# Both memory-key projections ahead of the own rows, and memory attention by request group, in an eight-core encoder layer step

## The chip, the cores and the metric

The program runs on all eight cores of one Trainium2 chip. Every core reads the same weights and works on its own slice of the tokens; nothing is exchanged between cores. The metric is the device time of the slowest core in microseconds (us). Before the change the median of three runs is 1076.32 us (1075.03 to 1077.01). The rows below are of core 4, the slowest of the profiled execution.

## The reference, cut to what matters

One layer of a streaming encoder for two request groups that share weights: a prompt group of 256 tokens and a sample group of 64. The part that the change touches is the memory projection, its norm and the cross-attention of branch C:

```python
mkv = rmsnorm(mem_prompt, g_mem[l]) @ w_mem_kv[l]        # 256 x 2048 @ 2048 x 2048
mk_p, mv_p = halves of mkv, each (1, 256, 4, 256)        # prompt group's memory
...
def mem_attend(cq, mem_k, mem_v):                        # 4 heads x 256
    s = jnp.einsum('bthd,bmhd->bhtm', cq, mem_k) * (C_DH ** -0.5)
    p = jax.nn.softmax(s, axis=-1)
    return jnp.einsum('bhtm,bmhd->bthd', p, mem_v)
...
branch_c = mem_attend(cq, mem_k, mem_v)   # prompt: mk_p, mv_p; sample: cache_mem_k, cache_mem_v
```

Around it stand, for both groups, the input projection of the normed rows (queries, keys, values and gates of three branches), an mLSTM branch A, a sparse attention branch B, the branch and output projections, and a feed-forward block with a short convolution. All weights are float32.

## The kernel before, in words

**Units.** The weights are cut into 588 units of 128 x 1024 floats (512 KB; some smaller), read in one fixed order. Each goes through four hands: SyncE (SP) issues its transfer as soon as the ring slot that it takes is free (ten slots at first, more once activations have died); ScalarE (ACT) rounds it into `w_hi` (L860); VectorE (DVE) writes the rest, `w_lo` (L1099), in the place of the raw weights; TensorE (PE) multiplies both parts (L532). `w_hi` has five slots, and the splits of unit u stand in the engines' programs four units ahead (LEAD = 4).

**Jobs.** A run of units that fills PSUM banks is a job. Own rows (44 rows of this core, 34 of the prompt and 10 of the sample group, stored as high and low parts, so 88) take one bank and four matmuls of 512 columns in a unit. `mem_k` takes two banks and 24 matmuls of 256 columns in a unit, `mem_v` two banks and 12 matmuls of 512 columns. Token jobs (`ak`, `av`, `mk`, `mv`) take three banks. There are four banks for all jobs; `job_list` writes the order and `mixed` lays wide units between own ones. Before the change: `mem_k` 0 in units 0 to 7 (banks 2, 3), `cq` 0 from unit 8, `mem_k` 1 in units 11 to 25 (banks 2, 3 again), `cq` 1 from 23, `mem_v` 0 in 27 to 39, `iq` from 40, `mem_v` 1 in 42 to 55, `aq` 0 in 56 to 63, `aq` 1 and `ak` with `g` 10 up to unit 87.

**Steps.** `schedule` hangs every other step behind a unit number; each engine does at unit u its share of unit u (PE) or u + 4 (ACT, DVE) and then the steps put there, in the order of its own program. So an engine that waits in a step holds its later splits. `sums` and `rms` make the reciprocal roots: 0 for the own rows, 1 and 2 for the memory rows (a column and a row form), behind units 5, 6 and 7. `own_parts` (L1117 to L1124) makes the own rows' parts, behind unit 2. `evict` of `mem_k` (L1197) multiplies the two banks by the row form on DVE and waits for the job's last unit. `turn` transposes evicted own rows, with the two parts added, and must wait for GpSimd (POOL) where positions are rotated (`aq`, `iq`).

**Memory attention before.** Four heads one after another: `c_scores` multiplies 44 query columns with the head's keys of both groups (512 columns) in one go and adds a mask that is -1e30 where row and keys are of different groups; softmax over 512 columns; `c_turn` transposes the probabilities in four tiles; `c_values` takes 8 matmuls of 128 columns of weights by 44. The steps of the heads are 3 units apart, the heads stand behind units 41 to 74, and `caches` (six loads of branch B on POOL's queue) behind unit 77.

## Time and profile before

| | |
|---|---|
| median of 3 runs | 1076.32 us |
| the profiled execution's own time | 1076.71 us |
| its span, first to last instruction, core 4 | 1074.9 us |
| spans of the eight cores | 1067.9 to 1074.9 us |
| granted TensorE clock, mean by core | 0.950 to 0.957 |
| PE / DVE / ACT / POOL busy | 931.0 / 862.9 / 742.5 / 49.8 us |
| HBM traffic | 316.48 MB read, 4.42 MB written, 299 GB/s |

The execution spends 1.8 us outside the span. Busy times are of one engine each and overlap. A matmul row's time is its latency, and successive matmuls overlap, so their cost is read from the distance between starts. The granted clock is the share of full speed that TensorE was given: 1.00 is 2.4 GHz, and a value between 0.5 and 1 in a window is a mixture of the two levels 1.2 and 2.4 GHz. The DMA share is the mean busy share of the core's 16 DMA engines.

### The profile page before, as it was taken

The page shows a single profiled execution, that of the slowest core. Times are in us where ns is not written, and L with a number is a line of the kernel's source. Part 1 is how long each engine was busy: PE and PEld are TensorE (multiplying, and loading weights), DVE is VectorE, ACT ScalarE, POOL GpSimd, SP SyncE. Part 2 cuts the span into 40 slices and gives each one's busy share as a digit, 9 for nine tenths or more (in the row PEclk, how much of TensorE's full clock was granted, in tenths as well). Part 3 has the DMA queues.
Part 4 walks back from the last instruction along what each step waited for, and adds up shares of the span by engine and source line. Part 5 has one row for each costly group of instructions (what it writes and reads, how often), then busy time and mean ns, then how long its engine had stood idle before and what let it go on. Part 6 is the DMA issues. An engine that isn't in the chain of part 4 may idle for free.

```text
span 1074.9 us, 12742 instructions; the slowest of 8 cores (1067.9 to 1074.9 us)
## 1 busy us (share of the span) xinstructions
PE 931.0 (87%) x4391; PEld 646.8 (60%) x4391; DVE 862.9 (80%) x1119; ACT 742.5 (69%) x977; POOL 49.8 (5%) x81
## 2 busy tenths in 40 slices
PE   5799998999998999999999987778878778778776
PEld 5697765876666677777776654444445445444443
DVE  4967876676996777778789988989888888888776
ACT  4646665687656666667668767878878788766674
POOL 0200012250000000200000000000000000000000
PEclk9889998999998999999999998989989998999999
DMA  9989988997997989699999999999999999999993
GB/s 264 305 242 333 261 228 250 264 313 235 285 309 223 265 282 314 204 300 327 331 333 327 337 335 316 332 338 324 344 325 334 331 327 341 326 336 334 325 335 139
DMA packets 88999, 321.74 MB, mean 299 GB/s; under 512 B 10407, under 2 KB 10611, under 8 KB 88424
## 3 DMA queue, kind: packets, MB, share of 16 engines
q1 hardware_dynamic: 86488, 312.69, 91.0%
q0 software_dynamic: 2448, 8.25, 2.5%
q8 instruction: 35, 0.57, 0.2%
q14 instruction: 28, 0.23, 0.1%
HBM read 316.48 MB, written 4.42 MB: 299 GB/s over the span
## 4 chain that ended last, share of the span: by engine, by line
PE 44%; DMA 26%; DVE 19%; ACT 7%; issue 3%; SPq 1%; ACTq 0%; DVEq 0%
PE bank L532 43%; DMA w_raw<-in_w 23%; DVE w_lo L1099 9%; ACT w_hi L860 4%; DMA w_raw_late<-in_w 2%; ACT conv L965 1%; DVE conv L1260 1%; DVE conv L1254 1%; DVE w_lo_more L1099 1%; PE bank L535 1%; DVE score L1349 1%; DVE w_lo_late L1099 1%; DVE top L1347 1%; SPq L499 0%; SPq L492 0%
## 5 line engine op out<-in xcount | busy, mean ns | idle before, releaser
L1099 DVE TENSOR_TENSOR w_lo<-w_raw,w_hi 128x1024 fp32r<-128x1024 f32 (+1 forms) x449 | 534.6, 1222 | 125.2 <-ACT w_hi L860 121.3
L860 ACT CAST w_hi<-w_raw 128x1024 fp32r<-128x1024 f32 (+1 forms) x449 | 456.3, 1043 | 155.4 <-PE bank L532 81.3
L532 PE MATMUL bank<-w_hi,h_parts 128*88 128x512 f32 x352 | 158.1, 449 | 57.5 <-DVE w_lo L1099 26.3
L532 PE MATMUL bank<-w_hi,x_own_parts 128*88 128x512 f32 x336 | 138.2, 411 | 5.0 <-DVE w_lo L1099 4.7
L532 PE MATMUL bank<-w_lo,x_own_parts 128*88 128x512 f32 x336 | 135.4, 403 | 0.0
L532 PEld LDWEIGHTS bank<-w_hi,h_parts 128*88 128x88 f32 x352 | 59.6, 169 | 119.1 <-DVE w_lo L1099 43.3
L1099 DVE TENSOR_TENSOR w_lo_more<-w_raw_more,w_hi 128x1024 fp32r<-128x1024 f32 x83 | 99.1, 1221 | 19.1 <-ACT w_hi L860 18.7
L860 ACT CAST w_hi<-w_raw_more 128x1024 fp32r<-128x1024 f32 x83 | 85.3, 1047 | 27.0 <-DMA w_raw_more<-in_w 25.4
L532 PE MATMUL bank<-w_hi,y_parts 128*84 128x512 f32 x176 | 77.4, 440 | 24.5 <-DVE w_lo L1099 15.1
L1099 DVE TENSOR_TENSOR w_lo_late<-w_raw_late,w_hi 128x1024 fp32r<-128x1024 f32 x56 | 67.1, 1222 | 13.6 <-ACT w_hi L860 13.2
L532 PE MATMUL bank<-w_lo,h_parts 128*88 128x512 f32 x180 | 76.2, 423 | 0.0
L532 PE MATMUL bank<-w_hi,x_hi 128*128 128x512 f32 (+2 forms) x192 | 71.5, 372 | 3.2 <-DVE w_lo L1099 2.9
L532 PEld LDWEIGHTS bank<-w_hi,x_own_parts 128*88 128x88 f32 x336 | 53.3, 159 | 30.2 <-DVE w_lo L1099 7.7
L860 ACT CAST w_hi<-w_raw_late 128x1024 fp32r<-128x1024 f32 x56 | 57.8, 1046 | 18.3 <-DMA w_raw_late<-in_w 16.7
L532 PE MATMUL bank<-w_hi,x_lo 128*128 128x512 f32 (+2 forms) x192 | 69.6, 362 | 0.0
L532 PE MATMUL bank<-w_lo,x_hi 128*128 128x512 f32 (+2 forms) x192 | 69.5, 362 | 0.0
L532 PEld LDWEIGHTS bank<-w_lo,x_own_parts 128*88 128x88 f32 x336 | 53.5, 159 | 22.2 <-issue 1.6
L532 PEld LDWEIGHTS bank<-w_hi,y_parts 128*84 128x84 f32 x176 | 28.1, 160 | 63.5 <-DVE w_lo L1099 31.4
L532 PE MATMUL bank<-mem_hi,w_hi 128*128 128x256 f32 x128 | 40.5, 316 | 16.8 <-DVE w_lo L1099 13.0
L532 PEld LDWEIGHTS bank<-consts,out_tokens 88*128 88x128 f32 x296 | 38.8, 195 | 12.5 <-ACT out_tokens L909 7.7
L532 PE MATMUL bank<-w_lo,y_parts 128*84 128x512 f32 x110 | 45.9, 418 | 0.0
L532 PEld LDWEIGHTS bank<-w_hi,x_hi 128*128 128x128 f32 x192 | 36.4, 190 | 13.6 <-DVE w_lo L1099 5.6
(334 smaller groups left out, 1463.6 us busy)
## 6 DMA issues: line engine op xcount, KB each, us to landing
w_raw<-in_w SPq DMA_DIRECT2D x441, 512.0 KB, 9.5
w_raw_more<-in_w SPq DMA_DIRECT2D x83, 512.0 KB, 15.7
w_raw_late<-in_w SPq DMA_DIRECT2D x56, 512.0 KB, 15.8
w_raw<-in_w SPq DMA_DIRECT2D x8, 344.0 KB, 8.1
mem_raw<-in_memT SPq DMA_DIRECT2D x4, 512.0 KB, 11.4
x_raw<-in_xT SPq DMA_DIRECT2D x2, 1024.0 KB, 10.1
mem_kT<-in_cache_mem_kT POOLq DMA_DIRECT2D x1, 1024.0 KB, 13.0
cache_mem_v<-in_cache_mem_v POOLq DMA_DIRECT2D x1, 1024.0 KB, 16.0
```

The lines of the kernel that those rows point to most:

```text
L532: return pe.matmul(out, lhsT, rhs, start=first, stop=last)
L535: return pe.transpose(out, in_, ident[0:in_.shape[0], 0:in_.shape[0]])
L860: act.copy(whi[:, u % NH, 0:FLOATS[u]], raw_of(u)).then_inc(s.w_hi, 1)
L965: act.activation(cb[:, j.i % 2, f, :], in_[:, f, HALO:R], ACT.Identity, bias=ccols[:, 3, k:k + 1], scale=ccols[:, 2, k:k + 1])
L1099: dve.tensor_tensor(lo_of(u), raw_of(u), f32(whi[:, u % NH, 0:FLOATS[u]]), ALU.subtract).then_inc(s.w_lo, 1)
L1254: own_.did(dve.scalar_tensor_tensor(c[:, f, :], u[:, f, 1:R - 1], ccols[:, 1, k0 + f:k0 + f + 1], c[:, f, :], ALU.mult, ALU.add))
L1260: last = dve.scalar_tensor_tensor(c[:, f, :], u[:, f, 0:R - 2], ccols[:, 0, k0 + f:k0 + f + 1], c[:, f, :], ALU.mult, ALU.add)
L1347: own_.did(dve.max(top8[0:H2, :], score[0:H2, :]))
L1349: own_.did(dve.match_replace(score[0:H2, :], top8[0:H2, :], score[0:H2, :], TAKEN))
```

## The change

**Order.** Both `mem_k` jobs come first: job 0 in units 0 to 7 on banks 2 and 3, job 1 in units 8 to 15 on banks 0 and 1. `cq` 0 is in units 16 to 26 (bank 0), `mem_v` 0 in 20 to 36, `cq` 1 in 29 to 40 (bank 1), `mem_v` 1 in 39 to 55, `iq` in 43 to 54. From unit 56 on the order of units is what it was.

**Norm steps.** The row form for the keys is made first, behind unit 7; the own rows' root behind unit 12 and the column form behind unit 14. `own_parts` moves from unit 2 to 9, the last `mem_squares` from 4 to 5. `evict` of `mem_k` 1 now stands behind unit 15 (before: 25), and the first own unit, 16, takes bank 0, which that step has to empty.

**Transfers on SP's queue.** The two halves of the token activations (1.25 MB each) are issued after units 14 and 22 (before: 22 and 30), the first of them with a wait for the memory squares; the own activations after unit 8 (before: 3), the constants after 5 (before: 6).

**Memory attention.** Three groups in the place of four heads: group 0 is the sample rows of all four heads (32 apart, 106 rows), groups 1 and 2 the prompt rows of two heads each (64 apart, 98 rows). Each scores only its own 256 keys, without the mask and its table; exp is taken straight from PSUM with the scale; normalising moves from the 512 probabilities to the values; `c_values` gives rows and a new step `c_back` transposes them. The steps are 2 units apart, behind units 44 to 66; `sums` 3, `rms` 3 and `caches` stand behind 68 (before: 77).

**Later steps.** `turn` and `take` of `aq` and `iq` are 4 units behind their job (before: 3), those of the branch jobs 3 (before: 2). `keys` is at unit 99 (98), `index` and `select` 2 units later each, the attention of branch B 4 units later, the decay steps 4 and `k_turn`, `a_scores` and `k_weights` 5.

```diff
-X_AT = (22, 22+8)
+X_AT = (14, 22)
...
-    order = ([k[0]] * k[0].length + mixed([*cq, *iq], k[1:] + v, START) + mixed(aq[0:1], [])
+    order = ([k[0]] * k[0].length + [k[1]] * k[1].length + mixed([*cq, *iq], v, START) + mixed(aq[0:1], [])
...
-        j.banks = list(range(4 - j.width, 4))
+        j.banks = [0, 1] if j.name == "mem_k" and j.i == 1 else list(range(4 - j.width, 4))
...
-    for n, t in enumerate((0, 1, 3, 4)):
+    for n, t in enumerate((0, 1, 3, 5)):
         put(t, ("mem_squares", n))
-    put(2, ("own_parts", 0))
-    for n in range(3):
-        put(5 + n, ("sums", n), ("rms", n))
+    put(k0.last, ("sums", 0), ("rms", 0))
+    put(k0.last + 2, ("own_parts", 0))
+    put(k0.last + 5, ("sums", 1), ("rms", 1))
+    put(k0.last + 7, ("sums", 2), ("rms", 2))
     for n in range(4):
-        put(job("mem_v", 0).first + 5 * n, ("x_squares", n))
-        put(job("mem_v", 0).first + 6 + 5 * n, ("x_gain", n))
+        put(job("mem_v", 0).first + 6 + 4 * n, ("x_squares", n))
+        put(job("mem_v", 0).first + 9 + 4 * n, ("x_gain", n))
...
-            late = 3 if j.name in ("aq", "iq") else 2 if j.name[0:2]=="br" else 2 if j.name=="out" else 2 if j.name=="up" else 2 if j.name=="down" and j.i<3 else 2
+            late = 4 if j.name in ("aq", "iq") else 3 if j.name in INPUTS else 2
...
-    end = chain(job("mem_v", 0).last + 2, heads[0] + heads[1], 3)
-    end = chain(max(job("mem_v", 1).last + 2, end), heads[2] + heads[3], 3)
+    end = job("cq", 1).last + 4
+    for n in range(CG):
+        if n:
+            end = max(end, job("mem_v", n - 1).last + 2)
+        end = chain(end, [[("c_scores", n)], [("c_turn", n)], [("c_values", n)], [("c_back", n)]], 2)
...
-                if j == 3:
+                if j == 8:
                     sp.dma_start(xo[:, :, :].rearrange("p k t -> p (k t)"), a["x_own"]).then_inc(s.x_in, 16)
...
-                for d in range(2):
-                    last = mm(M[0][0:R, :], cqT[:, 2 * h + d, :], kmT[:, 2 * h + d, :], d == 0, d == 1)
+                q, w = cqT[:, :, :].rearrange("p h t -> p (h t)"), C_STEP[n]
                 for d in range(2):
+                    for e, h in enumerate(C_HEADS_OF[n]):
+                        at, first = (2 * h + d) * R + (0 if n else RP), w * e
+                        cols = w if h < C_HEADS_OF[n][-1] else RP if n else RS
+                        last = mm(M[0][first:first + cols, 0:NMEM], q[:, at:at + cols],
+                                  kmT[:, 2 * h + d, 0 if n else NMEM:NMEM if n else 2 * NMEM], d == 0, d == 1)
...
-                    for t in range(4):
-                        last = mm(M[2][:, d * R:d * R + R], (vm if t < 2 else vc)[:, t % 2, c], cpT[:, t, :], t == 0, t == 3)
+                for t in range(2):
+                    for e, h in enumerate(C_HEADS_OF[n]):
+                        cols = w if h < C_HEADS_OF[n][-1] else RP if n else RS
+                        last = mm(M[2][w * e:w * e + cols, 0:256], cpT[:, t, w * e:w * e + cols], v[:, t, h * 256:h * 256 + 256], t == 0, t == 1)
...
+            def c_back(n):
...
+                m = C_ROWS[n]
                 for d in range(2):
+                    last = turn_(M[1][:, (2 + d) * P:(2 + d) * P + m], crow[0:m, d * P:d * P + P])
+                last.then_inc(s.c_backed, 1)
...
-            def c_scores(h):
-                act.wait_ge(s.c_max, h + 1)
-                act.activation(cp[0:R, :], cp[0:R, :], ACT.Exp, bias=cstat[0:R, 1:2], accum_out=cstat[0:R, 2:3]).then_inc(s.c_exp, 1)
...
+                act.activation(cp[0:m, :], M[0][0:m, 0:NMEM], ACT.Exp, bias=cstat[0:m, 1:2], scale=1.0 / 16, accum_out=cstat[0:m, 2:3])\
+                   .then_inc(s.c_exp, 1)
```

## Rows read from the trace of the kernel before

**Rows 1.** The page's chain that ended last: shares of the span by engine.

```profile
PE 44%; DMA 26%; DVE 19%; ACT 7%; issue 3%; SPq 1%; ACTq 0%; DVEq 0%
```

**Rows 2.** Windows: length; busy PE, PEld, DVE, ACT, POOL; granted clock, DMA share, GB/s.

```profile
35.00:60.00 25.00, 18.88 (x94) 17.26 (x95) 21.09 (x36) 12.18 (x16) 0.00 (x0) 0.73 0.80 268
...
89.00:153.00 64.00, 64.00 (x287) 48.11 (x286) 51.69 (x61) 40.10 (x51) 2.21 (x3) 1.00 0.90 270
153.00:169.00 16.00, 13.36 (x63) 8.62 (x62) 12.47 (x18) 12.07 (x20) 1.96 (x4) 0.90 0.97 265
169.00:200.00 31.00, 29.67 (x152) 22.67 (x151) 20.46 (x26) 17.71 (x27) 10.01 (x13) 0.89 0.83 242
200.00:455.00 255.00, 242.32 (x1253) 182.08 (x1252) 201.03 (x233) 166.29 (x234) 25.72 (x42) 0.99 0.89 272
455.00:551.00 96.00, 95.71 (x451) 72.99 (x450) 73.31 (x65) 68.42 (x76) 0.00 (x0) 1.00 0.97 316
551.00:1050.00 499.00, 403.68 (x1689) 241.48 (x1688) 430.03 (x621) 381.69 (x504) 2.77 (x5) 0.93 1.00 332
```

**Rows 3.** Timeline of PE, waits in units 5 to 66: start, time, instruction, [idle before].

```profile
35.99 0.31 PE L532 MATMUL bank<-consts,own_square_sum 128*88 128x1 f32 x2 [2.84 <-DVE own_square_sum L1124]
...
42.06 0.27 PE L532 MATMUL bank<-consts,mem_square_sum 128*128 128x1 f32 x1 [1.30 <-DVEq L1141]
...
54.16 0.55 PE L532 MATMUL bank<-mem_hi,w_hi 128*128 128x256 f32 x1 [3.83 <-DVE mem_kT L1197]
...
166.22 0.33 PE L535 MATMUL bank<-consts,c_probs 44*128 44x44 f32 x1 [2.64 <-DVE c_probs L1291]
...
178.24 0.28 PE L532 MATMUL bank<-consts,out_tokens 88*128 88x44 f32 x1 [1.33 <-issue]
```

**Rows 4.** Timeline of PE: neighbours in a mem_k unit and in an own unit.

```profile
20.04 0.28 PE L532 MATMUL bank<-mem_hi,w_hi 128*128 128x256 f32 x1
...
20.16 0.28 PE L532 MATMUL bank<-mem_lo,w_hi 128*128 128x256 f32 x1
...
117.05 0.39 PE L532 MATMUL bank<-w_hi,x_own_parts 128*88 128x512 f32 x1
117.28 0.39 PE L532 MATMUL bank<-w_lo,x_own_parts 128*88 128x512 f32 x1
```

**Rows 5.** PE: group of the scores; timeline, start of head 0's values and of what follows.

```profile
L532 PE MATMUL bank<-mem_kT,c_qT 128*44 128x512 f32 x16 | 7.9, 614 | 0.0
...
131.53 0.54 PE L532 MATMUL bank<-c_probsT,mem_v 128*128 128x44 f32 x4
...
133.24 0.48 PE L532 MATMUL bank<-w_hi,mem_hi 128*128 128x512 f32 x1
```

**Rows 6.** Timeline of PE: column halves in turn (44 columns), whole width (128 columns).

```profile
553.41 0.86 PE L532 MATMUL bank<-v_tokens,decays 128*44 128x129 f32 x12 [0.21 <-DVE v_tokens L1191]
554.07 0.42 PE L532 MATMUL bank<-C_state_T,q_inter 128*44 128x129 f32 x4
...
596.49 1.11 PE L532 MATMUL bank<-v_tokens,k_tokens 128*128 128x129 f32 x6
```

**Rows 7.** Timeline of DVE behind unit 7: root, eviction of mem_k, and four splits.

```profile
49.49 1.75 DVE L1169 RECIPROCAL mem_row_rms<-mem_row_rms 128x256 f32<-128x256 f32 x1 [0.48 <-ACT mem_row_rms L893]
...
52.77 1.29 DVE L1197 TENSOR_TENSOR mem_kT<-bank,mem_row_rms 128x512 f32<-128x512 f32 x2
53.98 4.62 DVE L1099 TENSOR_TENSOR w_lo<-w_raw,w_hi 128x1024 fp32r<-128x1024 f32 x4
```

**Rows 8.** Groups of DVE, 100 to 165 us: the token activations and the attention.

```profile
L1159 DVE TENSOR_TENSOR x_lo<-x_raw,x_hi 128x1024 fp32r<-128x1024 f32 x2 | 2.4, 1222 | 0.5 <-ACT x_sample_parts L888 0.5
...
L1298 DVE SCALAR_TENSOR_TENSOR c_probs<-bank,c_mask 44x512 f32<-44x512 f32 x3 | 2.0, 678 | 1.9 <-issue 1.9
```

**Rows 9.** Timeline of PE: waits in units 98 and 142.

```profile
241.83 0.61 PE L535 MATMUL bank<-consts,ak_and_small 128*128 128x128 f32 x3 [1.69 <-DVE index_weights L1326]
...
327.01 0.60 PE L535 MATMUL bank<-consts,q_probs 88*128 88x88 f32 x5 [1.63 <-DVE q_probs L1291]
```

More of the change, by code:

```diff
@@ L223, in schedule @@
     put(u + 4, ("gate_scan", 0))
-    u = chain(u + 8, [[("index_key", 0)], [("keys", 0), ("keys", 1)]], 1)
+    u = chain(u + 8, [[("index_key", 0)], [("keys", 0), ("keys", 1)]], 2)
     u = chain(u + 1, [[("index", n)] for n in range(4)], 2)
@@ L228, in schedule @@
         put(u + 3 * n, ("select", n))
-    u = chain(u + 3 * rounds, [[(step, g)] for g in range(4) for step in ("q_scores", "q_turn", "q_values")], 4)
+    u = chain(u + 3 * rounds + 2, [[(step, g)] for g in range(4) for step in ("q_scores", "q_turn", "q_values")], 4)
     u = chain(u, [[("row_cols", 0)], [("own_rows", 0)], [("decays", 0)]], 3)
-    u = chain(max(u, job("mk", 1).last + 2, job("mq", 1).last + 3), [[("k_turn", h), ("k_turn", h + 1)] for h in range(0, MH, 2)], 1)
+    u = chain(max(u + 1, job("mk", 1).last + 2, job("mq", 1).last + 3), [[("k_turn", h), ("k_turn", h + 1)] for h in range(0, MH, 2)], 1)
     u = chain(u, [[("a_scores", n)] for n in range(3)], 1)
@@ L471, in lo_of, with c_parts @@
             return part_of(u, wlo, wlo_x, wlo_a)
+        C_HEADS_OF, C_STEP = (range(4), (0, 1), (2, 3)), (32, 64, 64)
+        C_ROWS = (3 * 32 + RS, 64 + RP, 64 + RP)
+        def c_parts(n):
+            back = M[1][:, 2 * P:4 * P]
+            if n == 0:
+                in_ = back.rearrange("p (d h c) -> p h d c", d=2, h=4)[:, :, :, 0:RS]
+                hi, lo = (bst[2][:, :, c:c + RS].rearrange("p (h d) c -> p h d c", h=4) for c in (RP, R + RP))
+            else:
+                in_ = back.rearrange("p (d e c) -> p e d c", d=2, e=2)[:, :, :, 0:RP]
+                tiles = slice(4 * (n - 1), 4 * n)
+                hi, lo = (bst[2][:, tiles, c:c + RP].rearrange("p (e d) c -> p e d c", e=2) for c in (0, R))
+            return hi, lo, in_
         def row_block(j, t=2):
@@ new lines, in c_turn, with c_values @@
+            def c_turn(n):
+                pe.wait_ge(s.c_exp, n + 1)
+                if n:
+                    pe.wait_ge(s.c_pT, n)
+                m = C_ROWS[n]
+                for t in range(2):
+                    last = turn_(M[1][:, t * P:t * P + m], cp[0:m, t * P:t * P + P])
+                last.then_inc(s.c_turned, 1)
+            def c_values(n):
+                pe.wait_ge(s.c_pT, n + 1)
+                if n:
+                    pe.wait_ge(s.c_rows, n)
+                    pe.wait_ge(s.ctx_out, job("mem_v", n - 1).n + 1)
+                v, w = vm if n else vc, C_STEP[n]
+                for t in range(2):
+                    for e, h in enumerate(C_HEADS_OF[n]):
+                        cols = w if h < C_HEADS_OF[n][-1] else RP if n else RS
+                        last = mm(M[2][w * e:w * e + cols, 0:256], cpT[:, t, w * e:w * e + cols], v[:, t, h * 256:h * 256 + 256], t == 0, t == 1)
+                last.then_inc(s.c_valued, 1)
@@ L834, in a_state @@
                 mm(M[b][:, P + 1:2 * P + 2], kt[0:TS, 2, k], vt[0:TS, 2, h, 0:P + 1]).then_inc(s.state_psum, 1)
-            stages = {"sums": sums, "z_sums": z_sums, "turn": turn, "c_scores": c_scores, "c_turn": c_turn, "c_values": c_values,
+            stages = {"sums": sums, "z_sums": z_sums, "turn": turn, "c_back": c_back, "c_scores": c_scores, "c_turn": c_turn, "c_values": c_values,
                       "gate_rows": gate_rows, "index_key": index_key, "keys": keys, "index": index, "q_scores": q_scores,
```

143 lines of the change are left out of this document (77 added, 66 removed).

## The prediction

> **What bounds the kernel now.** I read the chain first: PE holds 44% of the span and DMA 26% [rows 1], so the bound changes hands on the way. The windows show where [rows 2]. From 551 us on the DMA engines are busy all the time (share 1.00, 332 GB/s) while PE has gaps: that stretch is paced by the weights. Between 455 and 551 us both are full (PE 95.7 of 96 us, DMA 0.97). Before 455 us it is PE and the steps around it: PE is busy 242 of 255 us from 200 on and 64 of 64 from 89 to 153, and DMA is at 0.80 to 0.97. A slot of the ring is freed by PE's use of it, so in the early part an earlier PE means earlier transfers, and the later part, a stream at its full rate, starts that much sooner and ends that much sooner. Time gained before 455 us should reach the end whole, as long as DMA has idle time to give: (1 - 0.80) x 25 + (1 - 0.90) x 64 + (1 - 0.97) x 16 + (1 - 0.83) x 31 + (1 - 0.89) x 255 = 5.0 + 6.4 + 0.5 + 5.3 + 28.1 = 45 us of idle DMA [rows 2].
>
> Then I looked for PE's lost time in those first 455 us. It has three kinds. **Waits**: three in the norm and key stage (2.84, 1.30, 3.83 us, all for DVE), one for probabilities (2.64), one for a rotation on POOL (1.33) [rows 3]. **Clock**: after the first three PE is granted 0.73 on average over 35 to 60 us, and 0.90 and 0.89 in 153 to 200 [rows 2]. **Work**: a mem_k unit is 24 matmuls 0.12 us apart, 2.9 us; an own unit four at 0.23, 0.92 us [rows 4]; a mem_v unit, 12 of 512 columns at the same distance, 2.8 us; and the attention of branch C, below.
>
> **The change part by part**, against the profiled execution: span 1074.9 us, own time 1076.7, 0.4 above the median of the runs.
>
> *Key stage, units 0 to 16.* The amount of work up to unit 55 is the same before and after (16 mem_k, 16 mem_v, 24 own units), and unit 55 ends at about 153 us; only stalls differ. What goes: unit 8, an own unit of 0.92 us, stood behind three sums, and unit 11 took again the banks that DVE had to empty after a chain of root, reciprocal (1.75) and eviction (1.29) [rows 7]. Removed are the waits, 2.84 + 1.30 + 3.83 = 8.0 us [rows 3], and the lower clock behind them, (1 - 0.73) x 25 = 6.7 us [rows 2], 14.7 together.
>
> What comes instead. Behind unit 7 DVE does the same chain of about 5.5 us (48.6 to 54.0 before [rows 7]), but now units 8 to 11 (4 x 2.9 = 11.5 us) are split already and feed PE: covered with about 3 us to spare; without that cover it would cost the old 3.8 us again. `own_parts`, five DVE steps of 4 us that ended at 36 us with the first wait [rows 3], sits in front of the split of unit 14, with 2 to 3 us to spare by the same count. Between unit 12 and 15 come two short roots of 1.4 us each, covered by units of 2.9. New is the wait of own unit 16 for the eviction of `mem_k` 1, which can't begin before unit 15 is done: 1.29 us [rows 7] and a signal, 1.5 us, with nothing to hide it (bounds 1.3, the row, to 3.8, what the same kind of wait was [rows 3]). The lower clock cost 6.7 us for 8.0 of waits, so I add as much again and a little, 2 us (0 to 3.8). Sum: 14.7 - 1.5 - 2 = 11 us, bounds 7 to 13.4.
>
> *Transfers.* The token activations (2.6 MB) move from about 61 and 77 us to about 40 and 55, and SP holds the weights behind them until the memory squares are summed, at about 39 us; units 15 and later are queued behind that wait. In 35 to 60 us DMA moved 268 GB/s at a share of 0.80 [rows 2], so 5 us stood free; 2.6 MB at 332 GB/s are 8 us. Up to unit 19 that makes 10.5 MB of weights, 2.1 of memory, 2.7 of caches and tables, 0.6 of own rows and constants and 1.3 of x: 17.2 MB, at some 300 GB/s landed at about 60 us and needed at 66; unit 26 in the same way at 75, needed at 78. I cost it at 0; if that cover of 3 to 6 us is not there, up to 3 us. The mask's table of 90 KB goes, 0.3 us of DMA, nothing.
>
> *Attention, work of PE.* Before, scores are 16 passes of 512 columns, 7.9 us [rows 5], and values 1.71 us a head, 6.8 us [rows 5]. After, scores are 8 + 4 + 4 multiplications of 256 columns, two passes each: 32 x 256 columns, as many as 16 x 512, and the values as many again, where 44-column passes stood. Taken one after another that is 7.9 + 7.9 against 14.7, a loss of 1.1 us. But successive ones write different column parts of the array. The row for this is branch A: with 44 columns in alternate halves, 12 passes of 129 columns start within 0.66 us (553.41 to 554.07), 0.055 us apart, where six of the whole width take 1.11 us with their latency, 0.11 apart within a run [rows 6]. So alternating halves go two at a time. Groups 1 and 2 are exactly that form, and group 0, four parts of 32 columns, at least that. Two at a time: 15.8 / 2 = 7.9 us, a gain of 6.8. Group 0 four at a time would give 2 more. Transposes: 16 small ones become 12 longer ones, about equal. I take 7 us, bounds -1.1 to 9.
>
> The Trainium skill, "TensorEngine Tiling (Array Packing)", section Tiling Modes, says that changing the tiling mode drains the TensorE, which speaks against this: six stages enter and leave such a mode. Priced by the latency of a 129-column pass here, about 0.27 us an entry or exit, that would be 3 us back, of which the old 44-column scores already paid a part; by it the forecast would be 1057. The row for branch A shows one entry wait of 0.21 us.
>
> *Attention, waits.* In units 56 to 63 eight own units need 8 x 0.92 = 7.4 us of PE but 8 x 1.15 = 9.2 of DVE (four splits in 4.62 [rows 7]), plus four times the token low parts (1.22 and 0.4 [rows 8]), 6.5 us, plus the attention's own: before, mask, maximum and normalising over 512 columns (0.68 [rows 8], 0.68, 0.48), now one maximum over 256. DVE is the bound there (12.5 of 16 us busy [rows 2], the rest is waiting on ScalarE), and DVE only loses some 2.5 us. So of PE's smaller work 2 us are lost in this stretch. Of the waits of 2.64 and 1.33 us [rows 3] I take half, 2.0: the probabilities' chain is shorter, but its steps stand 2 units apart instead of 3; the rotation has one unit more (0.92 us) for a wait of 1.33. Of the lower clock in 153 to 200 us, (1 - 0.90) x 16 + (1 - 0.89) x 31 = 5.0 us, I take half, 2.5. Sum: -2 + 2.0 + 2.5 = 2.5, bounds -1 to 9.
>
> *Caches and stores on POOL's queue.* Six loads of 0.8 MB move from unit 77 to 68, 2.4 us of DMA nearer to the stores of 2 MB behind unit 55; the rotation of `aq` 1 is queued behind them, and its `turn` has a unit more. DMA is at 0.97 in 153 to 169 and 0.83 after [rows 2]. Cost 0, at most 2.4.
>
> *Later steps.* `keys` one unit later meets the wait of 1.69 us, a changed phase of `q_turn` that of 1.63 [rows 9]. Half of the 3.3 taken: 1.5 us, bounds -3 (DVE, 201 of 255 us busy, meets its splits at worse places) to 3.3. The end of branch A hangs on `mv` 1 in unit 263, far behind the moved steps, so nothing there moves.
>
> **Sum.** 11 + 7 + 2.5 + 1.5 = 22 us. 1076.7 - 22 = 1054.7, against the median 1054.5. The bounds added up are 2 to 35; they will not all fall on one side.
>
> **The rivals.**
> (a) *Packing does nothing, DVE takes over.* The scores and values run one after another (-1.1 in place of 7), and DVE, whose busy time up to unit 77 hardly shrinks, holds the splits: gain 11 + 1 = 12 to 14 us, 1063. For it: DVE 51.7 of 64 us in 89 to 153 [rows 2]. Against it: [rows 6].
> (b) *The gain is taken back by transfers before 551 us.* DMA has 45 us to give, but in bursts it is full; if the stretch 455 to 551 (0.97, 316 GB/s) was already paced by weights, nothing is lost, since it only starts earlier; if the early x transfers leave units late, 3 to 8 us go: 1060 to 1062 with all else as forecast.
> (c) *More goes well.* Group 0 four at a time, both waits and all the lower clock: 22 + 2 + 2 + 2.5 + 2 = 30, 1046.
> (d) *Not what it says.* The banks come free as late as before, because DVE's longer list in units 8 to 15 is late by more than its 3 us of cover: the old waits return at units 12 to 16 (8 us and 6.7 of clock) and only attention and phases are left, 8 to 11 us, 1067.
> (e) *Slower.* The clock. From unit 16 on PE's wide work is cut by own units and waits. If after the wait at unit 16 PE stays at the lower level, each us of its work takes two; PE has some 100 us of work from there to unit 77, and from 22 us of it at the lower level the whole gain is gone. With 35 us, 1088. For it: three waits gave 0.73 over 25 us, 13.5 us at the lower level [rows 2]. Against it: 1.00 from 89 to 153 us with the same kind of work.
>
> **How the numbers follow.** Forecast 0.58, (a) 0.15, (b) 0.07, (c) 0.08, (d) 0.06, (e) 0.04, and 0.02 for no net change. The likeliest gives 1054.5. The forecast's own spread is 1050 to 1060; (c) reaches 1046, (a) 1063; with 1047 to 1065 no more than 2 in 10 is left out ((d), (e), no change, half of (c)). A difference within 0.2%, 2 us, can't be told from none. Faster: 0.58 + 0.15 + 0.07 + 0.08 + 0.06 = 0.94, less a little for the sum of small misses: 0.92. Same 0.03, slower 0.05.
>
> **What would show it.** Key stage: PE without a gap over 0.5 us from unit 0 to 15, one gap of 1.3 to 2 us before the first own unit at about 63 us, granted clock above 0.9 in 35 to 60 us, unit 55 done at about 139 us. Attention: score passes of 256 columns about 0.11 us apart, not 0.21; a stage below 1 us. Unit 77 done at about 180 us, not 200. Tail: DMA share 1.00 from about 530 us on and as long as before. I would be wrong if PE has new gaps at units 12 to 16 or 60 to 64, if its clock falls for more than 5 us after unit 16, or if the stretch from 200 us on grows.

## The result, and the profile after

The kernel after the change takes 1060.40 us (median of four, 1059.24 to 1061.42) beside 1076.66 us for the kernel before on the same chip: ratio 0.9851, with an interval of 0.9836 to 0.9867. That is 16 us faster, inside the range, 6 us short of the forecast of 1054.5. The profiled execution took 1059.73 us; its slowest core is core 1, with a span of 1057.9 us, and the eight spans run from 1050.7 to 1057.9. The rows below are of core 1. Here and below the ratios leave disturbed runs out and the medians don't; where the two tell different stories, both are named.

The page's chain that ended last, by engine; it answers to [rows 1]:

```profile
PE 45%; DMA 24%; DVE 21%; ACT 6%; issue 3%; SPq 0%; ACTq 0%; DVEq 0%
```

Most of the windows of [rows 2] again, with 60 to 89 us added (length; busy PE, PEld, DVE, ACT, POOL; granted clock, DMA share, GB/s):

```profile
35.00:60.00 25.00, 25.00 (x210) 24.95 (x209) 18.78 (x24) 8.64 (x10) 0.00 (x0) 1.00 1.00 328
60.00:89.00 29.00, 24.27 (x105) 18.44 (x105) 20.69 (x28) 17.35 (x21) 0.00 (x0) 0.88 0.97 305
...
153.00:169.00 16.00, 8.69 (x46) 5.59 (x44) 13.32 (x17) 10.62 (x18) 6.62 (x4) 0.99 0.98 310
169.00:200.00 31.00, 30.65 (x153) 27.18 (x154) 17.59 (x22) 17.76 (x22) 6.62 (x11) 0.84 0.86 271
200.00:455.00 255.00, 249.13 (x1248) 183.90 (x1247) 201.34 (x230) 167.95 (x234) 25.15 (x40) 0.97 0.82 270
...
551.00:1050.00 499.00, 404.62 (x1637) 240.40 (x1635) 431.50 (x607) 383.26 (x504) 2.76 (x5) 0.93 0.99 328
```

The windows are at the same clock times in both kernels, while the work has moved forward by up to 17 us, so a row here holds somewhat later work than its partner in [rows 2]. What can be read all the same: 35 to 60 us is now without a gap and at the full clock (it was 18.88 us of 25 at 0.73), and it has become a stretch in which DMA is full, 1.00. The loss has moved to 60 to 89 us (PE 24.27 of 29, clock 0.88). In 153 to 169 us PE is busy for only 8.69 of 16 us. From 200 to 455 us PE is busier than before, but its clock fell from 0.99 to 0.97. From 551 us on it is the same stream at DMA's full rate as before.

To see where time was won, the ends of units say more than windows. An end is that of PE's last matmul in a unit, taken as the median of the eight cores, in us from the start of the span:

| end of unit | 7 | 27 | 41 | 55 | 77 | 98 | 230 | 586 |
|---|---|---|---|---|---|---|---|---|
| before | 45.6 | 90.8 | 117.3 | 151.6 | 197.1 | 236.8 | 496.0 | 1060.2 |
| after | 37.1 | 84.4 | 110.6 | 139.5 | 184.7 | 223.2 | 478.5 | 1043.6 |
| gained | 8.5 | 6.4 | 6.7 | 12.1 | 12.4 | 13.6 | 17.5 | 16.6 |

Not every point is fair, because the order of the units changed. At unit 7 own parts and sums that stood ahead of it stand behind it now. Up to unit 41 the kernel after has multiplied ten `mem_v` units and 16 own ones, the kernel before eight and 18; with 2.8 and 0.92 us a unit that is 3.8 us more work done, against which only the turn of `cq` 1 (behind unit 39 before, 42 now) stands, so the 6.7 us there are too few. At unit 55 the counts are the same (16 `mem_k`, 16 `mem_v`, 24 own), and so they are at 77, 98 and 230.

Between those points PE's time can be taken apart: waits are the gaps between its instructions, clock is one minus the granted share, summed over the stretch, and work is what is left. Gains of the kernel after, as means of the eight cores, in us:

| units | gained | waits | clock | work |
|---|---|---|---|---|
| 0 to 55 | 11.3 | 4.6 | 3.8 | 2.9 |
| 55 to 98 | 2.5 | -3.0 | -0.9 | 6.3 |
| 98 to 198 | 15.1 | 8.7 | 4.7 | 1.7 |
| 198 to 230 | -11.5 | -2.6 | -6.0 | -2.9 |
| 230 to 586 | -0.4 | -0.4 | -0.4 | 0.4 |

The 2.9 us of work up to unit 55 are the attention's: two stages of scores, one of values and two of transposes stand ahead of it in both kernels. So the key stage gained 4.6 + 3.8 = 8.4 us, the attention 2.9 + 2.5 = 5.4, the later steps 15.1 - 11.5 = 3.6, and the rest lost 0.4. The work that moves from one side of unit 198 to the other is steps of branch A.

PE's waits of the first 455 us, in the timeline (start, time, instruction, [idle before <-releaser]):

```profile
67.22 0.73 PE L553 MATMUL bank<-w_hi,x_own_parts 128*88 128x512 f32 x1 [4.73 <-DVE mem_kT L1254]
...
108.04 0.47 PE L553 MATMUL bank<-w_hi,mem_hi 128*128 128x512 f32 x1 [1.29 <-DVE w_lo L1156]
...
156.41 0.39 PE L556 MATMUL bank<-consts,c_probs 98*128 98x98 f32 x2 [3.00 <-ACT c_probs L1040]
159.48 1.08 PE L553 MATMUL bank<-mem_v,c_probsT 128*64 128x256 f32 x8 [0.83 <-ACT c_probsT L1048]
162.27 0.42 PE L553 MATMUL bank<-w_hi,x_hi 128*128 128x344 f32 x1 [0.63 <-ACT out_tokens L954]
169.35 1.91 PE L553 MATMUL bank<-consts,out_tokens 88*128 88x44 f32 x8 [3.20 <-issue]
...
416.76 0.46 PE L553 MATMUL bank<-w_hi,branch_parts 128*88 128x512 f32 x1 [2.63 <-ACT out_tokens L954]
```

Three places stand out. The first own unit, 16, waits 4.73 us for the eviction of `mem_k` 1 (1.9 to 4.7 over the cores, 3.1 in the mean), not 1.5, and a wait of 1.29 us for a split stands before unit 39 on every core. Around units 63 to 68 there are four waits of 7.7 us together where before there were 2.64 + 1.33 [rows 3]. And unit 199, the first of the branch projections, waits 2.63 us for the eviction of `mo` 1, a wait that the kernel before did not have. The clock shows what each is worth:

```profile
170.00:180.00 10.00, 10.00 (x38) 9.01 (x39) 3.10 (x8) 4.40 (x7) 3.56 (x6) 0.56 0.67 218
...
410.00:420.00 10.00, 7.37 (x33) 5.82 (x31) 6.78 (x11) 5.69 (x10) 0.00 (x0) 0.89 0.69 259
420.00:430.00 10.00, 10.00 (x30) 5.41 (x29) 3.71 (x4) 5.37 (x9) 0.00 (x0) 0.50 0.44 146
430.00:440.00 10.00, 10.00 (x44) 7.92 (x44) 2.62 (x2) 4.11 (x6) 2.23 (x2) 0.76 0.30 101
```

After the wait at 414 to 416.8 us PE is without a gap and yet at 1.2 GHz until about 435 us: 0.50 for ten us and 0.76 for the next. The work of those 20 us would have taken 0.50 x 10 + 0.76 x 10 = 12.6 at the full clock, so on this core the wait of 2.6 us costs 1.1 + 5.0 + 2.4 = 8.5 us more of clock; the mean of the eight cores is 6.0 (the table above). DMA falls to a share of 0.30 meanwhile, as ring slots come free at half the rate.

### The profile page after: what moved, and what is told of

It is laid out like the page before. It is cut to its first block, busy times and chain, and to the rows that moved or that the text cites. A ratio compares the mean times of both kernels' runs of the same rounds, so it can differ in the third digit from the quotient of the medians.

```text
span 1057.9 us, 12689 instructions; the slowest of 8 cores (1050.7 to 1057.9 us)
## 1 busy us (share of the span) xinstructions
PE 923.0 (87%) x4371; PEld 641.4 (61%) x4371; DVE 854.5 (81%) x1107; ACT 740.9 (70%) x976; POOL 51.9 (5%) x80
## 4 chain that ended last, share of the span: by engine, by line
PE 45%; DMA 24%; DVE 21%; ACT 6%; issue 3%; SPq 0%; ACTq 0%; DVEq 0%
PE bank L553 44%; DMA w_raw<-in_w 18%; DVE w_lo L1156 11%; DMA w_raw_more<-in_w 4%; ACT w_hi L901 3%; DVE w_lo_more L1156 2%; DMA w_raw_late<-in_w 1%; ACT conv L1006 1%; PE bank L556 1%; DVE conv L1317 1%; DVE score L1411 1%; DVE conv L1311 1%; DMA mem_raw<-in_memT 1%; DVE top L1409 1%; DVE score L1399 0%
## 5 line engine op out<-in xcount | busy, mean ns | idle before, releaser
L553 PE MATMUL bank<-mem_hi,w_hi 128*128 128x256 f32 x128 | 37.9, 296 | 12.6 <-DVE w_lo L1156 12.6
L553 PEld LDWEIGHTS bank<-consts,out_tokens 88*128 88x128 f32 x296 | 41.0, 202 | 9.8 <-issue 3.6
L553 PE MATMUL bank<-w_lo,y_parts 128*84 128x512 f32 x110 | 45.6, 415 | 0.0
L553 PEld LDWEIGHTS bank<-w_hi,x_hi 128*128 128x128 f32 x192 | 37.2, 194 | 12.6 <-DVE w_lo L1156 3.4
## 6 DMA issues: line engine op xcount, KB each, us to landing
x_raw<-in_xT SPq DMA_DIRECT2D x2, 1024.0 KB, 12.1
```

Source lines behind the costliest of these rows:

```text
L553: return pe.matmul(out, lhsT, rhs, start=first, stop=last)
```

## The experiments

**The change in three parts.** Each of the first three kernels makes one part of the change in the kernel before; the fourth is the kernel after without the later steps.

`e1_order`, the order alone, the four heads of the attention as before:

```diff
+X_AT = (14, 22)
+    order = ([k[0]] * k[0].length + [k[1]] * k[1].length + mixed([*cq, *iq], v, START)
...
+    end = chain(job("cq", 1).last + 4, heads[0] + heads[1], 3)
```

> The kernel before with the order alone: both key jobs first on two pairs of banks, the norm steps and activation loads moved with them; memory attention head by head as before, its first head behind unit 44, the late steps where they were. Theory A (each part acts where it stands and a gain before 455 us reaches the end): the two traces differ by 12.1 us at unit 55 in the median over cores, of which 2.7 are attention; so about 9 us faster, 1067 us. Theory B (DVE's work sets the pace up to unit 77 and takes the gain back): within 2 us of before.

`e2_attention`, the three request groups in the old order of units:

```diff
+    for n in range(CG):
...
+        end = chain(end, [[("c_scores", n)], [("c_turn", n)], [("c_values", n)], [("c_back", n)]], 2)
```

> The kernel before with memory attention by request group alone, order and late steps as before. Theory A: six stages of 1.2 us and six of 0.2 in place of 17.6 us of PE work give about 9 us, of which 2 are lost in the units where DVE is the bound: 1069 us. Theory B (DVE sets the pace): DVE loses only some 6 us of its own work, and the gain is 3 us or less: 1073 to 1076 us.

`e3_later`, the eight stages that moved by a few units:

```diff
+            late = 4 if j.name in ("aq", "iq") else 3 if j.name in ("br0", "br1", "br2") else 2
...
+    u = chain(u + 8, [[("index_key", 0)], [("keys", 0), ("keys", 1)]], 2)
...
+    u = chain(u + 3 * rounds + 2, [[(step, g)] for g in range(4) for step in ("q_scores", "q_turn", "q_values")], 4)
```

> The kernel before with the late steps alone (turns of aq, iq and the branches, keys, index, select, attention of branch B, decays, k_turn, scores of branch A). Theory A: the moves take away some 12 us of waits and lower clock between units 98 and 198 and put a wait of 2.6 us before unit 199 with about 9 us of lower clock in its place: 2 to 5 us faster, 1072 to 1074 us. Theory C: they only follow the new order and do nothing by themselves: 1076 to 1077 us, without a wait at unit 199.

`e4_no_later`, the kernel after with those lines as before:

```diff
-            late = 4 if j.name in ("aq", "iq") else 3 if j.name in INPUTS else 2
+            late = 3 if j.name in ("aq", "iq") else 2
...
-    u = chain(u + 8, [[("index_key", 0)], [("keys", 0), ("keys", 1)]], 2)
+    u = chain(u + 8, [[("index_key", 0)], [("keys", 0), ("keys", 1)]], 1)
```

> The kernel after with the late steps put back: order and attention together. Theory A: the steps are worth 2 to 5 us net, so 1063 to 1065 us, with the waits of before between units 98 and 198 and none at 199. Theory C: 1060 us or less.

| kernel | median, us | ratio to before | interval |
|---|---|---|---|
| before, same chip | 1075.41 | 1 | |
| e1_order | 1070.33 | 0.9949 | 0.9923 to 0.9975 |
| e2_attention | 1075.13 | 0.9967 | 0.9938 to 0.9997 |
| e3_later | 1070.43 | 0.9957 | 0.9941 to 0.9972 |
| e4_no_later | 1062.49 | 0.9894 | 0.9867 to 0.9921 |

The three parts alone give 0.51 + 0.33 + 0.43 = 1.27%, and the whole gives 1.49%: they add up within their intervals, and none of them is a loss. For `e2_attention` median and ratio differ: five of the six runs that its ratio takes lie between 1068.8 and 1071.2 us and the sixth is at 1079.05, so the part is rather worth 5 us than 3.5. The shortfall isn't one bad part; each has a loss of its own in it. Three readings:

The order alone ends unit 55 at 142.7 us, 8.9 ahead of before, the 9 that were expected of it; at unit 98 it is 6.6 ahead (230.3 us), and by its ratio it ends 5.5 ahead. The gain was there and a part of it was lost on the way. It has the wait of unit 16 too, 4.41 us on its slowest core. That wait comes from the order, not from the attention.

The attention alone still has the old key stage with its waits (5.8 us for `mem_kT` on its slowest core, as on three cores of the kernel before). PE's waits of its first 200 us, in total, times, longest:

```profile
PE bank L552 <- DVE mem_kT L1253: 5.8, 2, 5.3
...
PE bank L552 <- DVE branch_parts L1158: 2.5, 1, 2.5
```

The 2.5 us for `branch_parts` are new: `sums` 3 now stand behind unit 68, close to the last parts of the attention; that this is their cause is read from the schedule alone. It reaches unit 98 at 229.4 us, 7.4 ahead of before, and keeps a part of it.

The later steps alone are worth 4.6 us by the ratio, three times the 1.5 that I gave them, and `e4_no_later`, which lacks them, is as much above the kernel after (0.9894 against 0.9851). PE's waits after unit 98, in the kernel before (236 to 455 us) and, in the second fence, in the kernel after (223 to 455 us):

```profile
PE bank L532 <- DVE w_lo L1099: 7.6, 7, 1.8
PE bank L535 <- DVE q_probs L1291: 2.1, 2, 1.6
PE bank L535 <- DVE index_weights L1326: 1.7, 1, 1.7
```

```profile
PE bank L553 <- DVE w_lo L1156: 2.9, 4, 1.6
PE bank L553 <- ACT out_tokens L954: 2.6, 1, 2.6
```

12.1 us have become 2.9, with the 2.6 of unit 199 beside them. When the later steps are undone they come back: the waits of `e4_no_later` up to 455 us include

```profile
PE bank L556 <- DVE q_probs L1348: 2.1, 2, 1.6
PE bank L556 <- DVE index_weights L1388: 1.3, 1, 1.3
```

But `e3_later` has the wait at unit 199, and `e4_no_later` has not. PE's wait in 400 to 440 us and then the windows of `e3_later` (core 6):

```profile
PE bank L532 <- ACT out_tokens L913: 2.6, 1, 2.6
```

```profile
420.00:430.00 10.00, 8.97 (x28) 5.93 (x28) 5.60 (x5) 5.87 (x9) 0.00 (x0) 0.57 0.42 155
430.00:440.00 10.00, 10.00 (x30) 6.75 (x30) 2.89 (x3) 4.17 (x7) 0.00 (x0) 0.58 0.30 105
```

The clock is 0.57 and 0.58 behind it. So the later steps win more than they show, and lose a part of it again at unit 199.

**Why unit 199 waits.** Timeline of ScalarE in the kernel after:

```profile
413.35 1.31 ACT L1120 ACTIVATE decays<-decays 128x368 f32<-128x368 f32 x3 [4.98 <-DVEq L1469]
...
416.02 0.68 ACT L954 ACTIVATE out_tokens<-bank,own_rms 88x512 f32<-88x512 f32 x1
```

The step `decays` moved behind unit 196. PE broadcasts there, DVE builds the exponents, and ScalarE, at its place in the same slot, waits 4.98 us for DVE. Unit 197 is the last of `mo` 1. Its eviction (416.02) is queued on ScalarE behind that wait, and `br2` 0, unit 199, takes the bank that this eviction empties. The kernel before has the same wait of ScalarE and no eviction close behind it:

```profile
429.08 1.31 ACT L1063 ACTIVATE decays<-decays 128x368 f32<-128x368 f32 x3 [4.99 <-DVEq L1407]
...
436.83 0.71 ACT L913 ACTIVATE out_tokens<-bank,own_rms 88x512 f32<-88x512 f32 x1
```

4.99 us there, and the eviction follows 7.8 us after it; PE did not wait.

Theory: ScalarE's wait in `decays` holds the eviction. Rival: DVE is simply late, the whole chain with it, and unit 199 would wait for its split anyway. `e5_decays_198` moves the whole step on all engines (and the two ahead of it); `e11_exp_198` moves ScalarE's exponentials alone, two units on, and leaves PE and DVE as they are.

```diff
-    u = chain(u, [[("row_cols", 0)], [("own_rows", 0)], [("decays", 0)]], 3)
+    u = chain(u, [[("row_cols", 0)], [("own_rows", 0)], [("decays", 0)]], 4)
```

> The kernel after with the three steps row_cols, own_rows and decays 4 units apart instead of 3, so that decays is at unit 198 and ScalarE evicts mo 1 (unit 197) before it waits for it; what follows moves by 3 units. Theory A: the wait of 2.6 us before unit 199 and the lower clock behind it (some 18 us long, 9 us lost) go: about 1050 us. Theory C (the stretch is long because of the work that was moved into it, and the clock falls with it in any case): 1059 to 1061 us.

This kernel, `e6_turn_aq0`, `e7_x_18` and `e9_serial` ran on another chip, where the kernel before takes 1082.4 us, so only ratios compare. `e5_decays_198`: 1062.06 us, ratio 0.9799 (0.9758 to 0.9840), against 0.9851 for the kernel after: better in the mean, intervals overlapping. Its ScalarE's timeline (core 6) shows why it is only half a cure:

```profile
413.71 1.31 ACT L1120 ACTIVATE decays<-decays 128x368 f32<-128x368 f32 x3 [6.47 <-DVEq L1469]
```

The wait of ScalarE is even longer, 6.47 us; it no longer stands ahead of the eviction, but ahead of splits, and unit 203 waits 2.7 us for a `w_lo`. The clock stays at 0.91 and 0.92 in 410 to 430 us, so most of the low clock is gone, and from unit 98 to 230 it needs 251.7 us against 255.3 (254.1 to 256.1, as means of the cores, in the three other kernels on its chip). PE's wait itself stayed; it stands at unit 203 now, with 2.7 us on every core.

`e11_exp_198`, in the first three lines of the diff the schedule, then ScalarE's half of the step under a name of its own:

```diff
     u = chain(u, [[("row_cols", 0)], [("own_rows", 0)], [("decays", 0)]], 3)
+    put(u - 1, ("decays_exp", 0))
...
-            def decays(_):
+            def decays_exp(_):
                 act.wait_ge(s.decay_in, 1)
```

> The kernel after, with ScalarE's half of the decays step (three exponentials) behind unit 198 instead of 196; the other engines keep theirs. ScalarE then evicts mo 1 (unit 197) and splits two units before it waits for DVE's decays. Theory A (the stretch lost 2.6 us of wait and up to 9 us of lower clock to that order): the wait before unit 199 goes, the clock in 410 to 440 us stays near 1.00, 5 to 9 us faster than the kernel after. Rival D (another wait comes, since k_turn behind unit 200 needs those exponentials, and the clock falls all the same): within 2 us of it.

Its partner on the same chip is `e10_after`, the kernel after once more:

> The kernel after itself, unchanged, beside the three that follow. Every theory: 0.985 of the kernel before.

`e10_after` takes 1060.81 us, ratio 0.9860 (0.9846 to 0.9873), against 1075.93 for before. `e11_exp_198` takes 1050.40, ratio 0.9783 (0.9747 to 0.9819). That is 10.4 us less than the kernel after by the medians and 8.3 by the ratios: one of the five runs in its ratio took 1062.52 us, the four others 1049.8 to 1050.9. ScalarE and the windows of `e11_exp_198` (core 5):

```profile
408.35 1.31 ACT L1121 ACTIVATE decays<-decays 128x368 f32<-128x368 f32 x3 [1.23 <-DVEq L1470]
```

```profile
420.00:430.00 10.00, 10.00 (x77) 8.25 (x76) 6.71 (x4) 4.51 (x6) 6.92 (x3) 1.00 0.48 163
430.00:440.00 10.00, 10.00 (x52) 7.77 (x51) 8.86 (x12) 6.11 (x8) 0.00 (x0) 1.00 0.65 207
```

ScalarE now waits 1.23 us for the same data, PE has no gap, and the clock is 1.00 throughout. In the mean of the cores the kernel after lost 2.6 us of wait and 6.0 of clock there, 8.6; units 198 to 230 now take 61.0 us where they took 69.1 (69.5 in `e10_after`), so 8.1 to 8.5 came back, while unit 198 ends where it did (409.3 us). DVE works as it did, so the rival falls: what cost the time was a waiting step ahead of an eviction on one engine. `e5_decays_198` also tells why: the step has to be moved where its data are ready, not only away from the eviction.

**The turn of `aq` 0.** PE waits 3.20 us before 169.35, "issue" by the profile. POOL's timeline in the kernel after shows for what: the rotation of `iq`, then that of `aq` 0, then `aq` 1.

```profile
141.53 0.84 POOL L1551 TENSOR_TENSOR rotating<-out_tokens,rope_own 88x128 f32<-88x128 f32 x1 [107.92 <-ACT out_tokens L954]
...
162.30 4.84 POOL L1551 TENSOR_TENSOR rotating<-out_tokens,rope_own 88x128 f32<-88x128 f32 x1 [15.70 <-ACT out_tokens L954]
...
168.88 0.31 POOL L1555 TENSOR_TENSOR out_tokens<-out_tokens,rotating 88x64 f32<-88x64 f32 x1
...
185.94 0.86 POOL L1551 TENSOR_TENSOR rotating<-out_tokens,rope_own 88x128 f32<-88x128 f32 x1 [12.38 <-ACT out_tokens L954]
```

The turn stands one unit later than before, and its rotation ends at 169.2 all the same, 6.9 us after it began. `e6_turn_aq0` gives it three units more:

```diff
-            late = 4 if j.name in ("aq", "iq") else 3 if j.name in INPUTS else 2
+            late = 7 if j.name == "aq" and j.i == 0 else 4 if j.name in ("aq", "iq") else 3 if j.name in INPUTS else 2
```

> The kernel after with turn and take of aq 0 seven units behind the job (unit 70) instead of four (67). The wait of 3.2 us before that turn stands for POOL's rotation, which takes 6.6 us there and 3 elsewhere. Theory A: wait and most of the lower clock behind it (granted 0.84 in 169 to 200 us) go, 4 to 6 us: 1055 us. Rival: the ring has only four units of lead there, PE then waits for DVE's splits, and 1 us or less is gained.

1063.07 us, ratio 0.9805 (0.9760 to 0.9850). Units 67 to 77 take 17.8 us instead of 22.6, as the wait and the low clock behind it go; but units 77 to 98 take 40.9 instead of 38.5. A window of `e6_turn_aq0` (core 6) and one line of its ScalarE:

```profile
170.00:180.00 10.00, 9.63 (x57) 8.23 (x56) 6.18 (x6) 5.40 (x7) 3.49 (x7) 1.00 1.00 314
```

```profile
180.53 1.05 ACT L901 CAST w_hi<-w_raw 128x1024 fp32r<-128x1024 f32 x1 [1.55 <-DMA w_raw<-in_w]
```

Clock 1.00 where it was 0.56, but DMA is at 1.00: ScalarE waits for each weight to land. Of 4.8 us won 2.5 go back at once. Up to unit 98 the new bound is DMA.

**The wait at unit 16.** The weights of unit 15 are queued on SP behind the activations. In the timeline of ScalarE and DVE of the kernel after the wait begins with a transfer:

```profile
55.54 1.05 ACT L901 CAST w_hi<-w_raw 128x1024 fp32r<-128x1024 f32 x1 [5.79 <-DMA w_raw<-in_w]
...
56.62 1.23 DVE L1156 TENSOR_TENSOR w_lo<-w_raw,w_hi 128x1024 fp32r<-128x1024 f32 x1 [4.28 <-ACT w_hi L901]
...
65.89 1.28 DVE L1254 TENSOR_TENSOR mem_kT<-bank,mem_row_rms 128x512 f32<-128x512 f32 x2
```

ScalarE stands 5.79 us for the weights of unit 15, DVE behind it 4.28; DVE then has five splits and two roots to do before it reaches the eviction at 65.89. If the early activations are the cause, they should be issued later. `e7_x_18`:

```diff
-X_AT = (14, 22)
+X_AT = (18, 24)
```

> The kernel after with the two activation loads behind units 18 and 24 instead of 14 and 22. In the trace unit 15's weights land 17.7 us after their issue, DVE idles 4.3 us for them, and its eviction before unit 16 is late: PE waits 1.9 to 4.7 us by core. Theory A: unit 15 lands 3 to 4 us earlier, the wait before unit 16 shrinks to 1.5 us: 1 to 3 us faster, 1058 us. Rival: the squares of the activations, steps behind unit 26, come to wait for the later loads: 1060 us or slower.

1064.75 us, ratio 0.9839 (0.9791 to 0.9887): beside 0.9851 for the kernel after, an interval of half a per cent can't show the 1 to 3 us that were expected. The trace shows a part of them. Unit 15 does land 3 to 4 us earlier, and PE waits 1.4 to 3.1 us before unit 16, 2.3 in the median of the cores; the three other kernels on this chip have the same program up to there and wait 2.1 to 4.7, 3.5 in the median. Unit 27 ends at 84.3 us, against 85.8 to 86.5 in those three, and at 84.4 in the kernel after on its own chip. So the early activations explain about 1 us of the wait. The rest stays, as now another split stands in the same place. DVE of `e7_x_18` (core 2):

```profile
61.54 1.22 DVE L1156 TENSOR_TENSOR w_lo<-w_raw,w_hi 128x1024 fp32r<-128x1024 f32 x1 [2.29 <-ACT w_hi L901]
62.69 1.28 DVE L1254 TENSOR_TENSOR mem_kT<-bank,mem_row_rms 128x512 f32<-128x512 f32 x2
```

The split of unit 19 waits for ScalarE, which waited 2.00 us for the weights, and the eviction is queued behind it; PE waits 3.1 us on this core. My reading of the rest is that the eviction stands behind splits whose weights come in a stretch where DMA is full; an eviction ahead of those splits was not tried, so this is argued, not shown.

**Does the packing hang on the order of the loops?** In the kernel after the passes of successive heads write different column parts. `e9_serial` exchanges the loops, so that the passes of one head follow each other:

```diff
-                for d in range(2):
-                    for e, h in enumerate(C_HEADS_OF[n]):
+                for e, h in enumerate(C_HEADS_OF[n]):
+                    for d in range(2):
```

> The kernel after with the two loops of the group matmuls exchanged, so that successive ones go to the same column part of the array. Same work, same results. In the trace the four of group 0 start within 13 ns and repeat each 216 ns. Theory A (packing carries the gain of PE's work): a stage of 1.2 us becomes 1.7 to 3.6 us, in all 6 to 8 us more PE work, of which most reaches the end: 1065 to 1068 us. Rival (PE's work was not the limit there): 1060 to 1062 us.

1069.04 us, ratio 0.9859 (0.9808 to 0.9910), not to be told from the kernel after, and its stages are as long as there: unit 45 takes 2.10 us in both. Passes in flight of group 0's scores, first in `e9_serial` (core 7, from 117.26 us), and which they are in 117.2 to 117.4 us; then in the kernel after (from 120.07). Columns of the windows: length, PE busy (passes), clock, DMA share, GB/s.

```profile
117.20:117.40 0.20, 0.14 (x4) 1.00 0.60 246
```

```profile
L553 PE MATMUL bank<-mem_kT,c_qT 128*32 128x256 f32 x3 | 0.4, 403 | 0.0
...
L553 PE MATMUL bank<-mem_kT,c_qT 128*10 128x256 f32 x1 | 0.4, 384 | 0.0
```

```profile
120.10:120.30 0.20, 0.20 (x4) 1.00 1.18 451
```

The first four passes of `e9_serial` are three of 32 columns and one of 10: four heads at once, although the program gives it head 0 four times first. So the experiment made no serial kernel and can't price the packing by its loss; it is inconclusive for that. It shows something else: the order of the loops doesn't matter here. The pass of 10 columns belongs to the last head, whose passes are the 13th to 16th of the program, and it starts with the first three. The price of packing is read from the groups of the kernel after (115 to 165 us, by form):

```profile
L553 PE MATMUL bank<-mem_kT,c_qT 128*64 128x256 f32 x8 | 2.2, 392 | 0.0
...
L553 PE MATMUL bank<-mem_kT,c_qT 128*32 128x256 f32 x12 | 1.1, 385 | 0.0
```

Sixteen passes of 256 columns take 1.1 us in group 0, four rounds of 0.216 us and the latency of the last: four at a time. The halves of groups 1 and 2 (64 and 34) go two at a time, each stage of eight passes 1.1 us.

**The best version.** `e12_exp_turn` is `e11_exp_198` with the line of `e6_turn_aq0`, `e13_exp_turn_caches` has besides the loads of branch B back behind unit 77 or so:

```diff
-    put(end, ("sums", 3), ("rms", 3), ("caches", 0))
+    put(end, ("sums", 3), ("rms", 3))
+    put(job("aq", 1).last + 3, ("caches", 0))
```

> The same as the one before, and turn of aq 0 behind unit 70 instead of 67. Alone that turn gained 5 us up to unit 77 and lost 2.5 again by unit 98, where units were split the moment they landed. Theory A: 2 to 3 us faster than the one before. Rival (transfers pace units 70 to 91 and take all of it): the same.

> The same as the one before, and the six loads of caches behind unit 77 instead of 68, where they were before the change. If the earlier loads are what fills DMA in units 70 to 91: 1 to 2.4 us (0.8 MB) faster than the one before. If the stores of 2 MB behind unit 55 and the earlier pace of PE fill it, as I expect: within 1 us.

| kernel, one chip | median, us | ratio to before | interval |
|---|---|---|---|
| before | 1075.93 | 1 | |
| e10_after | 1060.81 | 0.9860 | 0.9846 to 0.9873 |
| e11_exp_198 | 1050.40 | 0.9783 | 0.9747 to 0.9819 |
| e12_exp_turn | 1046.58 | 0.9718 | 0.9702 to 0.9734 |
| e13_exp_turn_caches | 1047.59 | 0.9750 | 0.9713 to 0.9786 |

`e12_exp_turn` beats both kernels, by 29.4 us the one before and by 14.2 the one after. Its waits up to 455 us (core 6):

```profile
PE bank L554 <- DVE mem_kT L1255: 4.2, 1, 4.2
PE bank L557 <- ACT c_probs L1041: 3.0, 1, 3.0
```

The two waits at unit 199 and at the turn of `aq` 0 are gone. The two shown, at unit 16 and for the probabilities, are what is left to win, beside 4.2 us in five short waits for splits behind unit 16. The place of the cache loads makes no difference that the runs can tell.

## Why the prediction was right in kind and 6 us off in size

The steps by the stretches of the table above, means of the cores (waits and clock up to unit 55; work up to 98; waits and clock from 55 to 98; all of 98 to 230; the rest):

| step | forecast | measured |
|---|---|---|
| key stage | 11 | 8.4 |
| attention, work of PE | 7 | 9.2 |
| attention, waits and clock | 2.5 | -3.8 |
| later steps | 1.5 | 3.6 |
| lost from unit 230 on | 0 | -0.4 |
| sum | 22 | 16.9 |

So two steps came out better than forecast (by 2.2 and 2.1 us) and two worse (by 2.6 and 6.3): that the sum missed by no more than 5 is in part luck. The times named ahead say the same: unit 55 was forecast for about 139 us and ended at 139.5, unit 77 for about 180 and ended at 184.7.

**That PE's time before 455 us reaches the end whole** held: 17.5 us at unit 230, 16.6 at the last, by the medians; DMA's idle time was enough.

**Attention, waits and clock: the step that failed, wrong in sign.** I took half of the waits of 2.64 and 1.33 us as gone, and half of the low clock. Instead the waits of units 55 to 98 grew by 3.0 us in the mean, on the slowest cores from 4.0 us to 3.00 + 0.83 + 0.63 + 3.20 = 7.7, and the low clock by 0.9 us. There are two causes. One is DVE, which is the bound in units 56 to 67 as I had written; but I priced that by DVE's own sum (2 us) and not by who waits for one of its steps. The scores of group 2 end on PE at 151.4 us. DVE takes their maximum only at 155.15, behind low parts of the token activations and two splits, ScalarE waits for that maximum, and `c_turn` waits 3.00 us for ScalarE:

```profile
155.15 0.42 DVE L1353 TENSOR_REDUCE c_stats<-bank 98x1 f32<-98x256 f32 x1
...
155.79 0.47 ACT L1040 ACTIVATE c_probs<-bank,c_stats 98x256 f32<-98x256 f32 x1 [2.74 <-DVE c_stats L1355]
```

The steps also stand two units apart now, not three; no run moved `c_turn` or the low parts, so how much each does is open. The other cause is the rotation on POOL, and this one is shown: with the turn three units later (`e6_turn_aq0`) units 67 to 77 take 4.8 us less, and `e12_exp_turn` ends 3.8 us ahead of `e11_exp_198` by the medians (7.0 by the ratios, with the run of 1062.52 us in one of them).

**Key stage: 2.6 us too much, by the 1.5 us at unit 16 and the transfers' "I cost it at 0".** The removal was as written: no waits in 35 to 60 us, clock 1.00, the reciprocal and eviction behind unit 7 covered by units 8 to 11. In the mean 9.2 us of waits and 6.0 of clock stood there before, 15.1 together, near the 14.7 of the forecast. Against them stand now not 1.5 but 3.1 us at unit 16, 1.3 at unit 39, which no term of the sum had, 2.1 of clock, where 2 were forecast, and 0.2 of small waits, 6.7 in all. The idle fifth of DMA that I had counted on in 35 to 60 us went with PE's stalls: the share is 1.00 now, 0.98 to 1.00 also in `e7_x_18`, where the activations come later, and unit 15's weights came 5.8 us late. My row for the landing times was an average rate; the cover of 3 to 6 us was not there. Rival (b) had this cover missing and named 1060 to 1062, where the time came out; but the missing cover is worth at most the 2.6 us of this step, and the larger loss lay in the attention.

**Attention, work: the mechanism was right, the size too small by 2.2 us.** Stages of scores and values take 1.17 us each (7.0 for six), the transposes 0.2 each (1.2 for six), 8.2 in all, against 17.6 before: four times 2.07 and 1.79, four transposes of 0.54; that is 9.4 by stages and 9.2 by the table. Group 0 goes four at a time, the part of rival (c) that came true, and the old transposes were dearer than "about equal" said. I had given the Trainium skill's rule ("TensorEngine Tiling (Array Packing)", Tiling Modes) that a change of mode drains TensorE a price of 3 us and a forecast of 1057. A stage of group 0 is 1.17 us, of which four rounds make 0.86; that leaves 0.3 for latency and change of mode together, less than the 0.54 that an entry and an exit at 0.27 each would add to it. The trace doesn't bear out the whole price.

**Later steps: underrated in both directions.** I gave half of two waits. From unit 98 to 198 the later places took away 8.7 us of waits and 4.7 of low clock, and at unit 199 they put 2.6 and 6.0 (`e11_exp_198` takes these two away again). How much they are worth without that wait can be read from `e11_exp_198` (0.9783) against `e4_no_later` (0.9894): about 12 us. The step was mis-sized by looking only at the waits that stood in the trace, not at what is queued behind each step in its new place. "Nothing there moves" was said of the end of branch A; it holds for `mv`, but the eviction that suffered was of `mo` 1, a job that no line of the change touches.

**The rivals.** (a), no packing, is out by the passes four and two at a time. (d) is out: the banks were free. (e), the clock, did not happen where I put it, from unit 16 on (3.5 us there on core 1, 2.1 in the mean), but its mechanism did, at unit 199: one wait, then PE busy at the lower level.

## What to carry to other kernels

When a step is moved, list for each engine what its program has behind the step, and ask for each whether the step's data are ready there: a step that waits 5 us on ScalarE is free behind an eviction and cost 8 to 10 us ahead of it. Price a wait of PE with its clock: here 2.6 us became 8.6 in the mean of the cores and 11 on the slowest. Don't count on DMA's idle share in a stretch where PE stands still: here it was gone (0.80 to 1.00) once the stalls were. And when two orders of work are compared at a point in time, take a point at which both have done the same work.
